# Seven block products for eight in the down projection of two MLP layers

### What is the reference?

```python
def mlp_sq_relu(h, w1, w2):
    return jnp.square(jax.nn.relu(h @ w1)) @ w2

...
for i in range(DEPTH_2):
    kind, j = i % N_MIXERS, i // N_MIXERS
    y = rms_norm_2(h, norm1[i])
    if kind == 0:
        y = mixer_a(y, a_wqkv[j], a_q_gain[j], a_k_gain[j], a_wo[j], cos, sin)
    elif kind == 1:
        y = mixer_b(y, b_win[j], b_conv[j], b_wout[j])
...
    h = h + y
    h = h + mlp_sq_relu(rms_norm_2(h, norm2[i]), mlp_w1[i], mlp_w2[i])
```

### What does the change do?

The down projection is taken in groups of 512 hidden rows. Hidden activations, weights and output are split in two both ways, and the group's product is computed as seven block products with sums of blocks. Four weight blocks of a group are split from its two panels, one of them changed in place; VectorE forms the differences in `form_seven`, three of which lie in buffers of their own. ScalarE rounds all blocks, GpSimd makes the low halves of the four, VectorE those of the three. VectorE also forms four sums of hidden blocks, and adds each block's accumulator to x after each product, which TensorE goes on accumulating on. The high halves lie in a ring of six units of 128x1024 in place of two buffers of 128x2048. The order alternates four blocks, an up panel, three blocks, an up panel, with three up panels ahead.

```diff
+    def add_item(self, split, shape, raw, lo, panel=None, formed=0, settled=0, halves=True, by_vector=False):
+
+        item = Buffers()
+        item.shape, item.raw, item.lo, item.panel, item.formed, item.settled, item.halves = shape, raw, lo, panel, formed, settled, halves
         if split:
-            self.split.append(p)
+            n = -(-shape[0] * shape[1] // HI_UNIT)
+            self.hi_at = (self.hi_at + -self.hi_at % n) % self.hi_units
+            units = list(range(self.hi_at, self.hi_at + n))
+            self.hi_at = (self.hi_at + n) % self.hi_units
+            item.hi = units[0]
+            item.hi_before = max(self.hi_holder[i] for i in units)
+            for i in units:
+                self.hi_holder[i] = len(self.items)
+            item.order, item.by_vector = len(self.split), by_vector
+            self.n_low, self.n_own = self.n_low + (not by_vector), self.n_own + by_vector
+            item.low = self.n_own if by_vector else self.n_low
+            self.split.append(len(self.items))
+        self.items.append(item)
...
+    def add_seven(self, w, rows, turn, between):
+
+        t = len(self.items)
+        pair = [self.place(((w[rows:rows + D // 2, c:c + WIDE], 0),), (HK, WIDE, WIDE), SLOTS, end) for c, end in ((0, t + 1), (WIDE, t + 5 + len(between)))]
+        part = lambda buf, c, r: self.view(buf(self.slot[pair[c]]), pair[c])[:, r::2]
+        raw = lambda c, r: lambda: part(lambda s: self.slots[s], c, r)
+        low = lambda c, r: lambda: part(lambda s: self.lo[:, s], c, r)
+        own = lambda i: (lambda: self.own[:, i], lambda: self.own_lo[:, i])
+        shape = (HK // 2, WIDE, WIDE)
+        group = Buffers()
+        group.pair, group.first, group.n = pair, t, self.n_formed
+        group.b, group.t = [[raw(c, r) for c in range(2)] for r in range(2)], [own(3 * turn + i)[0] for i in range(3)]
+        t1, t3, t2, t4 = range(group.n + 1, group.n + 5)
+        self.n_formed = t4
+        add = lambda *parts, **kinds: self.add_item(True, shape, *parts, halves=False, **kinds)
+        add(raw(0, 0), low(0, 0), panel=pair[0], settled=t1)
+        add(raw(0, 1), low(0, 1), panel=pair[0], settled=t4)
+        group.own = [len(self.items), len(self.items) + 1, len(self.items) + 4 + len(between)]
+        add(*own(3 * turn + 1), formed=t2, settled=t4, by_vector=True)
+        add(*own(3 * turn), formed=t1, settled=t2, by_vector=True)
+        for piece in between:
+            self.add(piece)
+        add(raw(1, 0), low(1, 0), formed=t3, settled=t3)
+        add(raw(1, 1), low(1, 1), panel=pair[1], settled=t2)
+        add(*own(3 * turn + 2), formed=t4, settled=t4, by_vector=True)
+        return group
+
+    def form_seven(self, dve, group):
+
+        V = self.nc.vector
+        (b11, b12), (b21, b22) = ([x() for x in r] for r in group.b)
+        t1, t2, t4 = (x() for x in group.t)
+        for p in group.pair:
+            dve.wait_ge(self.full[self.slot[p]], self.landed[p])
+        V.tensor_tensor(t1, b12, b11, ALU.subtract).then_inc(self.formed, 1)
+        V.tensor_tensor(b12, b22, b12, ALU.subtract).then_inc(self.formed, 1)
+        dve.wait_ge(self.formed, group.n + 1)
+        V.tensor_tensor(t2, b22, t1, ALU.subtract).then_inc(self.formed, 1)
+        dve.wait_ge(self.formed, group.n + 3)
+        V.tensor_tensor(t4, b21, t2, ALU.subtract).then_inc(self.formed, 1)
+
+    def lower_own(self, dve, i):
+
+        item = self.items[i]
+        dve.wait_ge(self.hi_ready, item.order + 1)
+        self.nc.vector.tensor_tensor(item.lo(), item.raw(), self.hi_view(item).bitcast(F32), ALU.subtract).then_inc(self.own_ready, 1)
+
...
+    def round_next(self, act):
+
+        item = self.items[self.split[self.rounded]]
+        w = item.shape[2]
+        if item.formed:
+            act.wait_ge(self.formed, item.formed)
+        else:
+            act.wait_ge(self.full[self.slot[item.panel]], self.landed[item.panel])
+        if item.hi_before >= 0:
+            act.wait_ge(self.used, item.hi_before + 1)
+        self.nc.scalar.copy(self.hi_view(item)[:, :, 0:w], item.raw()[:, :, 0:w]).then_inc(self.hi_ready, 1)
+        self.rounded += 1
...
+    def round_behind(self, act, n, stop):
+
+        while self.rounded < len(self.split) and self.split[self.rounded] < stop and self.items[self.split[self.rounded]].hi_before < n:
+            self.round_next(act)
...
+            item = self.items[self.split[q]]
+            w = item.shape[2]
+            if item.by_vector:
+                self.reduced += 1
+                continue
+            if item.settled:
+                pool.wait_ge(self.formed, item.settled)
             pool.wait_ge(self.hi_ready, q + 1)
-            lo, raw, hi = self.view(self.lo[:, s], p, True), self.view(self.slots[s], p, True), self.view(self.hi[:, q % 2], p, True)
-            half = self.shape[p][0] // 2
-            for k in (slice(0, half), slice(half, 2 * half)):
-                last = self.nc.gpsimd.tensor_tensor(lo[:, k], raw[:, k], hi[:, k].bitcast(F32), ALU.subtract)
+            n_part = 2 if item.halves else 1
+            for i in range(n_part):
+                k = slice(i * item.shape[0] // n_part, (i + 1) * item.shape[0] // n_part)
+                last = self.nc.gpsimd.tensor_tensor(item.lo()[:, k, 0:w], item.raw()[:, k, 0:w],
+                                                    self.hi_view(item)[:, k, 0:w].bitcast(F32), ALU.subtract)
...
+HI_UNIT = KD * PW // 2
+HI_UNITS = 4
+MORE_UNITS = 2
...
+N_UP = FF // PW
+N_DOWN = N_UP // 2
+SEVEN = ((0, 0, 0, 0), (1, 1, 0, 0), (4, 0, 0, 1), (3, 1, 1, 1), (5, 0, 1, 1), (6, 1, 0, 1), (2, 0, 1, 0))
+FRESH = (0, 1, 3)
+FIRST_ITEMS = 4
+LEAD_UP = 3
+
+
 def mlp_order():
 
 
-    NP, quarters = D // PW, FF // D
-    order = [(1, 0, n) for n in range(NP)]
-    for q in range(quarters):
-        if q + 1 < quarters:
-            order.append((1, q + 1, 0))
-        order += [(2, q, n) for n in range(NP)]
-        if q + 1 < quarters:
-            order += [(1, q + 1, n) for n in range(1, NP)]
+    order = [("up", u, ()) for u in range(LEAD_UP)]
+    for n in range(N_DOWN):
+        for items in (range(FIRST_ITEMS), range(FIRST_ITEMS, len(SEVEN))):
+            order.append(("down", n, items))
+            u = 2 * n + LEAD_UP + (1 if items[0] else 0)
+            if u < N_UP:
+                order.append(("up", u, ()))
     return order
...
-            for kind, q, n in order:
-                i = NP * q + n
-                w = st.take_split(pe)
-                if kind == 1:
-                    if i >= 2:
-                        pe.wait_ge(squared, i - 1)
+            for kind, n, items in order:
+                if kind == "up":
+                    w = st.take_split(pe)
+                    if n >= 2:
+                        pe.wait_ge(up_free, n - 1)
                     for h in range(2):
                         left, right = lambda a, k: w[a][:, k, h * P:(h + 1) * P], lambda b, k: yT[b][:, k, :]
-                        if i + h == 0:
+                        if n + h == 0:
                             dense_behind(nc, up[0][0][:], left, right, lambda k: ahead.ready(pe, k))
                         else:
-                            last = dense(nc, up[i % 2][h][:], left, right)
-                else:
-                    if n < 2:
-                        pe.wait_ge(hidden, NP * q + NP // 2 * (n + 1))
-                    for j in range(NT):
-                        u = NT * (2 * q + n // 2) + j
-                        if n % 2 == 0 and u >= NT:
-                            pe.wait_ge(emptied, u - NT + 1)
-                        last = dense_half(nc, acc[j][:], lambda a, k: hid_parts[a][:, q % 2, k, j * P:(j + 1) * P],
-                                          lambda b, k: w[b][:, k, :], n % 2)
-                        if n % 2 and j + 1 < NT:
-                            last.then_inc(filled, 1)
-                last.then_inc(st.used, 1)
+                            last = dense(nc, up[n % 2][h][:], left, right)
+                    last.then_inc(st.used, 1)
+                    continue
+                pe.wait_ge(hidden, 2 * n + 2)
+                for i in items:
+                    block_of, chain, _, _ = SEVEN[i]
+                    w = st.take_split(pe)
+                    for s in range(2):
+                        if i >= 2:
+                            pe.wait_ge(drained, 14 * n + 2 * (i - 2) + s + 1)
+                        elif n:
+                            pe.wait_ge(drained, 14 * (n - 1) + 2 * (6, 5)[i] + s + 1)
+                        for a, b in ((0, 0), (0, 1), (1, 0)):
+                            for k in range(2):
+                                last = nc.tensor.matmul(acc[chain][s][:], hid_parts[a][:, (2 * n + k) % 4, block_of, s * P:(s + 1) * P], w[b][:, k, :],
+                                                        start=(i in FRESH and a + b + k == 0), stop=(a + k == 2), skip_group_check=i not in FRESH)
```

(225 more changed lines are left out.)

33 lines of the change are left out of this document (11 added, 22 removed).

### Where does the old version spend its time?

How to read it: one execution, slowest core, us unless ns; L and a number is a source line. 1 busy time by engine, 2 the same in 40 slices (tenths; PEclk the granted TensorE clock), 3 DMA queues, 4 the chain that set the end, 5 groups by cost and what they waited for, 6 DMA issues and landing times. The chain is left out here.

```text
span 2923.3 us, 51387 instructions
## 1 busy us (share of the span) xinstructions
PE 2751.5 (94%) x22943; PEld 2150.0 (74%) x22943; DVE 1110.8 (38%) x1554; ACT 916.8 (31%) x1458; POOL 827.3 (28%) x360
## 2 busy tenths in 40 slices
PE   7999989888989998888999999999999999999999
PEld 5877877777774333334899989987888888888887
DVE  5435765664551121113543465353211123331111
ACT  4133243352351000002365446543322232242222
POOL 2322332132120000001322332322443434434443
PEclk9999999999999999999999999999999999999999
DMA  7112202103165999996312221321232223322331
GB/s 281 49 33 63 66 3 63 63 3 106 47 246 216 426 427 427 427 427 267 128 58 73 73 74 57 88 72 59 100 101 95 93 87 101 101 87 88 99 101 58
DMA packets 171438, 397.02 MB, mean 136 GB/s; under 512 B 9519, under 2 KB 99604, under 8 KB 145876
## 3 DMA queue, kind: packets, MB, share of 16 engines
q1 hardware_dynamic: 170240, 390.34, 36.5%
q10 hardware_dynamic: 980, 3.40, 0.3%
HBM read 387.36 MB, written 4.19 MB: 134 GB/s over the span
## 5 line engine op out<-in xcount | busy, mean ns | idle before, releaser
L189 POOL TENSOR_TENSOR weight_ring_lo<-weight_ring,weight_hi 128x1024 fp32r<-128x1024 f32 (+2 forms) x288 | 701.0, 2455 | 1741.5 <-ACT weight_hi L175 1699.0
L175 ACT CAST weight_hi<-weight_ring 128x2048 fp32r<-128x2048 f32 (+1 forms) x144 | 271.4, 1886 | 553.6 <-PE late L247 310.1
L247 PE MATMUL late<-weight_hi,latT_hi 128*128 128x512 f32 x572 | 175.0, 428 | 0.0
L228 PE MATMUL late<-latT_hi,weight_hi 128*128 128x512 f32 x680 | 168.0, 389 | 0.0
L228 PE MATMUL late<-latT_hi,weight_ring_lo 128*128 128x512 f32 x680 | 167.9, 389 | 0.0
L228 PE MATMUL late<-latT_lo,weight_hi 128*128 128x512 f32 x680 | 167.9, 389 | 0.0
L247 PE MATMUL late<-weight_ring_lo,latT_hi 128*128 128x512 f32 x572 | 157.0, 397 | 0.0
L247 PE MATMUL late<-weight_hi,latT_lo 128*128 128x512 f32 x572 | 156.1, 395 | 0.0
L228 PEld LDWEIGHTS late<-latT_hi,weight_hi 128*128 128x128 f32 x680 | 127.6, 188 | 26.6
L228 PEld LDWEIGHTS late<-latT_lo,weight_hi 128*128 128x128 f32 x680 | 127.6, 188 | 26.5
L228 PEld LDWEIGHTS late<-latT_hi,weight_ring_lo 128*128 128x128 f32 x680 | 127.6, 188 | 26.5
(11 more groups left out here) (696 smaller groups left out, 5212.9 us busy)
## 6 DMA issues: line engine op xcount, KB each, us to landing
weight_ring<-in_mlp_w SPq DMA_DIRECT2D x64, 1024.0 KB, 5.3
weight_ring<-in_w_gate SPq DMA_DIRECT2D x41, 1024.0 KB, 15.7
weight_ring<-in_w_down SPq DMA_DIRECT2D x38, 1024.0 KB, 14.7
weight_ring<-in_w_up SPq DMA_DIRECT2D x36, 1024.0 KB, 12.6
weight_ring<-in_a_wqkv SPq DMA_DIRECT2D x36, 1024.0 KB, 5.1
weight_ring<-in_w_mod SPq DMA_DIRECT2D x24, 1024.0 KB, 5.7
weight_hi_spare<-in_w_up SPq DMA_DIRECT2D x16, 1024.0 KB, 12.5
weight_hi_spare<-in_w_down SPq DMA_DIRECT2D x16, 1024.0 KB, 14.5
```

The lines of the kernel that those rows point to most:

```text
L175: self.nc.scalar.copy(self.view(self.hi[:, q % 2], p, True), self.view(self.slots[self.slot[p]], p, True)).then_inc(self.hi_ready, 1)
L189: last = self.nc.gpsimd.tensor_tensor(lo[:, k], raw[:, k], hi[:, k].bitcast(F32), ALU.subtract)
L228: last = nc.tensor.matmul(dst, left(a, k), right(b, k), start=(a + b + k == 0), stop=(a == 1 and k == KD - 1))
L247: last = nc.tensor.matmul(dst, left(a, HK * r + k), right(b, k), start=(r + a + b + k == 0), stop=(r == 1 and a == 1 and k == HK - 1))
```

### How fast was the old version?

| | before |
|---|---|
| median of three runs | 2932.56 us (2928.22 to 2933.51) |
| profiled execution, its time | 2925.05 us |
| span of the profile | 2923.3 us |
| TensorE (PE) busy | 2751.5 us, 94% |
| VectorE (DVE) busy | 1110.8 us, 38% |
| ScalarE (ACT) busy | 916.8 us, 31% |
| GpSimd (POOL) busy | 827.3 us, 28% |
| first MLP, products | about 2033 to 2381 us |
| second MLP, products | about 2573 to 2919 us |

### Did it help?

Faster: a run takes 1.0% less time than it did.

| | before | after |
|---|---|---|
| median | 2930.39 us (2923.56 to 2933.51, 4 runs) | 2899.47 us (2894.08 to 2905.35, 4 runs) |
| ratio | | 0.9898, 95% interval 0.9866 to 0.993 |
| span of the profile | 2923.3 us | 2892.3 us |
| TensorE busy, instructions | 2751.5 us, 22943 | 2711.8 us, 22751 |
| VectorE busy | 1110.8 us | 1490.5 us |

The kernel is about 31 us faster; the forecast was 2901 us. Thirteen further executions of the kernel before, against which the ratios of the experiments are taken, have a median of 2928.00 us; against these it is 28.5 us. The four executions after lie in two pairs, at 2894 and at 2905 us, and the one profiled took 2894.08 us. TensorE has 192 instructions fewer, twelve for each of eight groups in two layers.

The account below looks back on a forecast made before the run. The prediction took TensorE to bound the kernel in both MLP stages; -43.5 (products) + 4 (second up panels) + 7.5 (layer ends) = -32, hence about 2901 us, range 2889 to 2921.

Parts of the forecast that it names:

- fewer products on a full engine: Down projection in both MLPs: 12 fewer products, eight times, in two layers, 192 x 0.227 = 43.5 us at most off TensorE.
- VectorE and the others have room: Per 40.8 us period of the MLPs: VectorE some 28 us, GpSimd 19, ScalarE about 18; fits if the order suits.
- The second up panel of a period: Its relu, rounding and low half, some 8.1 us against three blocks of 8.16; priced 0.3 us, fourteen times: 4 us.
- The end of a layer: No up panel covers the last hidden chunk's some 10 us chain on 8.16, plus late low halves: 3 to 4 us per layer.
- The rival of mutual slowing: VectorE and GpSimd slow each other; 112 blocks wait about 0.5 us each, over 50 us: about 2945 us; slower 0.04.

### Why was the prediction right?

**The main cause: fewer products on a full engine.** The forecast said that TensorE bounds the kernel in both MLP stages and that 192 products of 0.227 us leave it, 43.5 us. That holds. Before and after, TensorE is busy throughout in the middle of both MLPs at a granted clock of 1.00, and a period (two up panels and the down products of 512 hidden rows) shrinks from 43.5 to 40.8 us. With twelve products per group put back, and nothing else of the change undone, the kernel took 2935.02 us against 2899.47, and its second MLP 349.2 in place of 331.9 us. The 2.7 us per group that this adds also filled a wait at each layer's end, so the second MLP grew by 17.2 us: 21.8 for the products less about 4.5 for that wait and the slow products behind it.

**VectorE and the others have room.** VectorE was forecast at 28 us per period and took 31.6; ScalarE at 18 and took 15.8; GpSimd at 19 and took 20.5 (each from its busy time in 200 us of the second MLP). Part of VectorE's excess is collision with GpSimd (2.94 in place of 1.22 us for one subtraction of 128x1024). With the low halves of all weight blocks made on GpSimd, and none on VectorE, the time was 2898.84 us, the same within the scatter, so this part of the change carries none of the gain.

**The second up panel of a period: overpriced.** The forecast set some 8.1 us of relu, rounding and low half (its terms, 1.3, 1.9 and 4.75, add up to 7.95) against the 8.16 us of the three blocks ahead of that panel, and then gave it 0.3 us fourteen times, 4 us. The panel comes behind three blocks only twelve times, six in each layer. In the trace its low half is ready at 2134.48 and TensorE takes it at 2134.65, in step; it cost 0.02 to 0.04 us a time, some 0.4 us in all. The chain as reckoned was right; the margin laid on top was not supported by a row.

**The end of a layer: the mechanism was right in part, the price too low.** The forecast was 3 to 4 us per layer, for a chain from the last hidden rows to the last blocks that no up panel covers. Measured were a wait of 2.8 us and then 1.9 us of slower products (20.93 us for 84, 19.0 at full pace), 4.7 together. The wait was there as forecast, since no up panel stands between the last hidden rows and their blocks. The fall of the granted clock to 0.50 behind the wait was not in the sum at all. With the hidden blocks rounded one block earlier the wait was 0.99 us and the 84 products took 19.30 us, so the two go together here. The Trainium skill, "TensorE: Matmul & The Clock Gate", section "What's actually happening", says that the gate has two states, 1.2 and 2.4 GHz, and that activity releases it; the 0.50 and 1.00 of these rows agree. The run with the rounding moved also splits the wait: about 1.0 of the 2.8 us is the uncovered chain that the forecast had in mind, about 1.1 the rounding of hidden blocks that stood one block late in ScalarE's order, which it did not name, and up to 0.7 the collision of VectorE with GpSimd.

**The norm behind the first MLP: left out.** Before, a tile of x was complete every 2.7 us and its norm ran under the products of the next. Now two tiles are completed by the sixth block and two by the seventh, and ScalarE waited for the last block before it squared any. From the last product's end to the next stage's first product it is 12.15 us in place of 7.4, 4.7 us that the sum did not hold. About 3.7 of them lie ahead of the first normed tile, for which TensorE waits 3.59 us where it did not wait before, and 1.0 behind it, where the granted clock is 0.80 in place of 1.00. Without that wait of ScalarE the distance was 11.0 us in one run, 1.1 us less; that is a net gain, since VectorE's scaling of the first tile then stood beside GpSimd and took 2.14 us in place of 0.75. The rest, late tiles, VectorE's order and the clock, was not taken apart.

**The rival of mutual slowing.** The forecast's strongest way to a slower kernel was that VectorE and GpSimd slow each other and each block waits 0.5 us for it. They do slow each other, 2.94 us for a subtraction of 1.2 and 5.76 for 4.77, but no block waits for it in the middle of a layer, where TensorE has no gap. At the layer's end it costs up to 0.7 us of the 2.8. Within a group the program lets a block start as soon as VectorE has added to x what the block two before it left, and between groups, but for the last, an up panel stands, so each such addition has at least the 2.7 us of a block to hide behind.

**The sum.** -43.5 from the products; +0.4 for second up panels and +0.5 for the first blocks of the two layers (11.15 us for four blocks in place of 10.88); +9.4 at the two ends; +4.7 at the norm: -28.5, which the traces show as -28.6. The medians differ by 30.9, the two traces by 31.0; 2.4 us of the latter lie ahead of the first MLP, where nothing was changed and where kernels that are alike up to there begin the MLP anywhere from 2028.7 to 2039.0 us. Against the thirteen further executions of the kernel before, the median is 28.5 us lower. The forecast's -32 had 11.5 us given back; the traces have 15. That it came so close was partly luck: one term too high stood against two too low or absent, and the scatter did the rest.

### What carries over to other kernels?

Where TensorE has no gap over a stage, products taken out count at their full distance (0.227 us here), provided the chains around them still fit under the work that is left: lay each chain against the products that cover it; here a margin on a chain that fitted was 4 us where 0.4 were measured. Look for what a shorter stage gives back at its ends: the last panel's chain with nothing to cover it, outputs that now complete together instead of in turn, a wait left in an engine's order. Count the clock with a stall: here 2.8 us of standing cost another 1.6 to 1.9 us of slow products (20.93 us for 84, against 19.30 with a short stall and 19.0 by their distance), and shortening the wait by 1.8 us gained 3.4 to 3.5 us in each MLP.

### What did the runs show of the hardware?

- A subtraction on VectorE with both inputs in on-chip memory outside the accumulators took 2.94 us beside GpSimd's subtraction and 1.22 us without it. Additions with one input in an accumulator kept their 0.68 us beside GpSimd. A scaling of 128x1024 took 2.14 us in place of 0.75 beside GpSimd; it ended at 2372.75, 0.5 us behind GpSimd's last instruction. The Trainium skill, "SBUF — State Buffer", section "Who interferes with whom", says that a VectorE instruction with two SBUF inputs contends with a GpSimd instruction that reads SBUF, and one with at most one does not outside certain modes; the 2.94 us of the subtraction and the unchanged 0.68 us of the additions agree. In which mode the scaling ran, which has one such input, no run shows.
- The fall of the clock can move: with the wait ahead of the last group cut to 0.99 us the products behind it kept full pace, but the norm that followed took 13.7 us, at a granted clock of 0.75, where it had taken 12.2 at 0.86. Nearly half of the 3.4 us gained in that layer was lost again there. The kernel with twelve products per group put back, which has no wait ahead of the last group of the first MLP, shows the same: behind an equal wait of 3.59 us for the first normed tile these two took 10.0 us to the next stage, at a granted clock of 0.66. The changed kernel and the one with all low halves on GpSimd, which waited 2.8 and 3.0 us ahead of the last group, took 8.56 and 8.30 us there, at 0.80 and 0.79.
